# An expert loop rotated by one unit, and a gather in two fp32r passes

**Trace summary.** The page is one execution under the profiler, slowest core; times in us unless marked ns, Lnnn a source line. Parts: engine busy times, 40 slices in busy tenths (PEclk is TensorE's granted clock), DMA queues, the critical chain, the costliest instruction groups (busy, mean ns, idle before and its releaser), DMA issues.

```text
span 1851.9 us, 20762 instructions
## 1 busy us (share of the span) xinstructions
PE 1608.9 (87%) x7602; PEld 1306.7 (71%) x7603; DVE 1261.1 (68%) x934; ACT 989.5 (53%) x776; POOL 84.0 (5%) x65
## 2 busy tenths in 40 slices
PE   1466899998977999998997997997997997997997
PEld 1334678886766788886885885885885885885885
DVE  8995554546545445444885885885885886786786
ACT  5232443335442434434774774774774774775774
POOL 5650000000000000000000000000000000000000
PEclk9877999998987999999998998998998998999999
DMA  5038546554512355553995995996996897897792
GB/s 117 1 49 257 178 148 203 183 182 144 164 45 91 114 184 198 183 187 119 376 376 188 357 372 212 362 373 220 349 372 234 322 374 259 291 379 284 292 365 93
DMA packets 189323, 425.72 MB, mean 230 GB/s; under 512 B 15360, under 2 KB 18432, under 8 KB 189184
## 3 DMA queue, kind: packets, MB, share of 16 engines
q1 hardware_dynamic: 188640, 421.99, 65.2%
q0 software_dynamic: 576, 2.10, 0.3%
HBM read 418.55 MB, written 1.05 MB: 227 GB/s over the span
## 4 chain that ended last, share of the span: by engine, by line
PE 76%; DVE 10%; issue 7%; ACT 5%; SPq 1%; DMA 1%; ACTq 0%; POOL 0%; DVEq 0%; POOLq 0%
PE ps L1195 23%; PE ps L1197 23%; PE ps L1196 23%; ACT high L547 3%; PE ps L1489 2%; PE ps L1238 2%; PE ps L1455 2%; DVE low L930 1%; DVE s_ring L894 1%; DVE s_ring L890 1%; DVE s_work L894 1%; SPq L357 1%; DVE s_work L890 1%; DVE xn L998 1%; DVE x L1000 1%
## 5 line engine op out<-in xcount | busy, mean ns | idle before, releaser
L930 DVE TENSOR_TENSOR low<-raw,high 128x2048 fp32r<-128x2048 f32 x393 | 895.6, 2291 | 425.2 <-ACT high L547 424.7
L547 ACT ACTIVATE high<-raw 128x2048 fp32r<-128x2048 f32 x393 | 750.8, 1916 | 397.5 <-PE ps L1197 381.3
L1195 PE MATMUL ps<-high,xT_hi 128*128 128x512 f32 x1376 | 553.6, 402 | 51.0 <-issue 39.1
L1196 PE MATMUL ps<-low,xT_hi 128*128 128x512 f32 x1376 | 545.2, 396 | 0.0
L1197 PE MATMUL ps<-high,xT_lo 128*128 128x512 f32 x1376 | 544.7, 396 | 0.0
L1195 PEld LDWEIGHTS ps<-high,xT_hi 128*128 128x128 f32 x1376 | 264.4, 192 | 111.4 <-issue 41.5
L1197 PEld LDWEIGHTS ps<-high,xT_lo 128*128 128x128 f32 x1376 | 264.1, 192 | 57.0
L1196 PEld LDWEIGHTS ps<-low,xT_hi 128*128 128x128 f32 x1376 | 264.7, 192 | 53.8
L1195 PE MATMUL ps<-high,hidT_hi 128*128 128x512 f32 x592 | 231.2, 391 | 1.0 <-DVE hidT_lo L948 1.0
L1197 PE MATMUL ps<-high,hidT_lo 128*128 128x512 f32 x592 | 230.4, 389 | 0.0
L1196 PE MATMUL ps<-low,hidT_hi 128*128 128x512 f32 x592 | 230.3, 389 | 0.0
(11 more groups left out here) (273 smaller groups left out, 839.1 us busy)
## 6 DMA issues: line engine op xcount, KB each, us to landing
raw<-in_moe_w SPq DMA_DIRECT2D x336, 1024.0 KB, 6.6
raw<-in_ffn_w SPq DMA_DIRECT2D x31, 1024.0 KB, 5.1
raw<-in_s_w_glu SPq DMA_DIRECT2D x8, 1024.0 KB, 9.8
raw<-in_w_kv SPq DMA_DIRECT2D x8, 1024.0 KB, 5.0
raw<-in_w_q SPq DMA_DIRECT2D x4, 1024.0 KB, 5.1
raw<-in_w_o SPq DMA_DIRECT2D x4, 1024.0 KB, 5.0
raw<-in_ffn_w SPq DMA_DIRECT2D x4, 512.0 KB, 4.5
x<-in_x SPq DMA_DIRECT2D x1, 1024.0 KB, 6.1
```

The source lines that it names most:

```text
L547: nc.scalar.activation(high[:, n % SPLIT, :], raw[:, n % RING, :], ACT.Copy)\
L930: TT(low[:, n % SPLIT, :], raw[:, n % RING, :], high[:, n % SPLIT, :].bitcast(F32), ALU.subtract)\
L1195: mm(out, left[0], right[0], start=first, stop=False)
L1196: mm(out, left[0], right[1], start=False, stop=False)
```

**Timings so far.**

- time, median of three runs (lowest to highest): 1847.71 us (1846.97 to 1850.75)
- span of the profiled execution: 1851.9 us
- PE (TensorE matmul) busy: 1608.9 us, 87%
- DVE (VectorE) busy: 1261.1 us, 68%
- ACT (ScalarE) busy: 989.5 us, 53%
- chain that ended last: PE 76%, DVE 10%, issue 7%, ACT 5%
- one expert of one block (1567 to 1711 us): PE 128.77, DVE 109.60, ACT 92.18 us busy in 144 us
- granted TensorE clock in that expert: 0.95 of full speed

**Computes.**

```python
def moe_swiglu(h, w_router, b_router, w1, w3, w2):
    logits = jnp.dot(t, w_router).astype(jnp.float32) + b_router.astype(jnp.float32)
    top_v, top_e = lax.top_k(logits, MOE_TOPK)
    top_w = jax.nn.softmax(top_v, axis=-1)
    ...
    def expert_block(args):
        xb, e = args
        return jnp.dot(jax.nn.silu(jnp.dot(xb, w1[e])) * jnp.dot(xb, w3[e]), w2[e])

    yb = lax.map(expert_block, (xin, blk_e)).reshape(total, D)
    out = jnp.zeros((N + 1, D), t.dtype).at[row_tok].add(
        (yb.astype(jnp.float32) * row_w[:, None]).astype(t.dtype))
```

**Patch.** The loop over the experts has `E - 1` turns, and the last expert stands behind it. An expert is split into `begin` (gather of a second block, unit 0 up to its gate and product) and `rest` (units 1 to 6, and the gather of the next expert's first block). `begin` of the next expert is issued between `rest` and `combine` of this one. The transposes of the weighted one-hots, which stood at the head of the loop, go into unit 3 (`turn`). The tokens are multiplied by their gain and split into a high and a low fp32r part once, ahead of the loop, and each gather is two fp32r passes; what it leaves in PSUM is split directly.

```diff
+FIRST_UP = 3
+TURN = 3
+assert ORDER[FIRST_UP] == ("w3", 0, 1)
...
-        xn = sb("xn", [P, NT, D])
+        xg_hi = sb("xg_hi", [P, NT, D], F32R)
+        onehot = sb("onehot", [P, NT, S], F32R)
+        xg_lo = sb("xg_lo", [P, NT, D], F32R)
...
# ScalarE
+            def swiglu(base, i, walk, order, at0, units, blocks, steps, scaled=False, turn=None):
...
-                for j in range(units + 1):
+                for j in steps:
                     if j >= 1:
                         walk.upto(min(at[("w1", j, 0)] + SPLIT if j < units else end, end))
...
                     if j < units:
                         walk.upto(min(at[("w1", j, 1)] + SPLIT, end))
                         used(at[("w1", j, 1)], i)
...
                             nc.scalar.activation(gate_sb[b][:, 0:w], ps[:, b, 0:w], ACT.Silu,
                                                  scale=rstd[:, b:b + 1] if scaled else 1.0)\
                                 .then_inc(sem("gate_ready"), one)
+                    if j == TURN and turn:
+                        turn()
...
+            def rest(i, blocks, last=False):
+
+                def turn_weights():
+                    act.wait_ge(sem("weighted_T"), i + 1)
+                    nc.scalar.activation(weightedT, ps[:, 0, :].rearrange("p (t s) -> p t s", t=BLOCKS), ACT.Copy)\
+                        .then_inc(sem("weightedT_ready"), 1)
+
+                walk = expert_pieces(make_high, i, FIRST_UP + SPLIT - 2)
+                swiglu(i * STEPS + FFN_STEPS, i, walk, ORDER, MOE0, UNITS, blocks, range(1, UNITS + 1),
+                       turn=turn_weights)
+                if not last:
+                    high_of_first_block(i + 1)
+                    walk.upto(MOE0 + PER_EXPERT + SPLIT)
+                used(MOE0 + PER_EXPERT - 1, i)
                 for half in range(2):
                     for b in range(blocks):
-                        last = nc.scalar.activation(y_rows[:, b, half * BK:(half + 1) * BK],
+                        done = nc.scalar.activation(y_rows[:, b, half * BK:(half + 1) * BK],
                                                     ps[:, 4 + 2 * b + half, :], ACT.Copy)
-                    last.then_inc(sem("y_rows"), 1)
+                    done.then_inc(sem("y_rows"), 1)
...
# VectorE
+            for t in range(NT):
+                dve.wait_ge(sem("xg_high"), t + 1)
+                TT(xg_lo[:, t, :], xg_full[:, t, :], xg_hi[:, t, :].bitcast(F32), ALU.subtract)\
+                    .then_inc(sem("xg_ready"), 1)
...
+            with dve.Fori(0, E - 1) as i:
+                by_blocks(dve, i, rest)
+                by_blocks(dve, i + 1, begin)
+                add_up(i)
+                weighted_one_hots(i + 1)
+                one_hots(i + 2)
+            by_blocks(dve, E - 1, lambda i, blocks: rest(i, blocks, last=True))
+            add_up(E - 1)
...
# TensorE, in swiglu
                     if j < units:
                         if j >= 1:
                             pe.wait_ge(sem("gate_ready"), after(base, j - 1, blocks - 1, blocks))
+                        if turn and j == TURN + 1:
+                            pe.wait_ge(sem("weightedT_ready"), i + 1)
                         up_half(range(blocks), lhs, at[("w1", j, 0)], 0, i)
...
                     if j < units and width(order, j, units) == BK:
-                        if j == 0:
-                            up_banks_free()
+                        if turn and j == TURN:
+                            pe.wait_ge(sem("gate_ready"), after(base, j, blocks - 1, blocks))
+                            turn()
                         for k in range(2):
                             up_half([2 + b for b in range(blocks)], lhs, at[("w3", j, k)], k, i)
...
# TensorE, the gather and the loop
-                        last = mm(ps[:, 2 * b + half, k * P:(k + 1) * P],
-                                  xn[:, t, kt * P:(kt + 1) * P], onehot[:, t, b * P:(b + 1) * P],
-                                  start=(t == 0), stop=(t == NT - 1))
+                        for part in range(2):
+                            last = mm(ps[:, 2 * b + half, k * P:(k + 1) * P],
+                                      xg[part][:, t, kt * P:(kt + 1) * P], onehot[:, t, b * P:(b + 1) * P],
+                                      start=(t == 0 and part == 0), stop=(t == NT - 1 and part == 1))
...
+            def begin(i, blocks):
+
+                if blocks == BLOCKS:
+                    for half in range(2):
+                        gather_half(i, 1, half)
+                    pe.wait_ge(sem("xTe_ready_1"), i + 1)
                 else:
-                    by_blocks(pe, i, gather_end(0))
+                    pe.sem_inc(sem("gathered_1"), 1)
+                pe.wait_ge(sem("xTe_ready_0"), i + 1)
+                swiglu(i * STEPS + FFN_STEPS, i, ORDER, MOE0, UNITS, blocks, token_block, range(1), None)
...
-            gather_first(0, 0)
-            gather_first(0, 1)
-            by_blocks(pe, 0, gather_end(1))
-            with pe.Fori(0, E) as i:
-                pe.wait_ge(sem("xTe_ready"), (i + 1) * BLOCKS)
-                pe.wait_ge(sem("weighted_ready"), NT * i + NT)
-                for b in range(BLOCKS):
-                    for t in range(NT):
-                        last = nc.tensor.transpose(ps[:, 3, b * S + t * P:b * S + (t + 1) * P],
-                                                   weighted[:, t, b * P:(b + 1) * P], ident[:])
-                last.then_inc(sem("weighted_T"), 1)
-                by_blocks(pe, i, hidden)
-                by_blocks(pe, i + 1, gather_end(1))
+            for half in range(2):
+                gather_half(0, 0, half)
+            by_blocks(pe, 0, begin)
+            with pe.Fori(0, E - 1) as i:
+                by_blocks(pe, i, rest)
+                by_blocks(pe, i + 1, begin)
                 by_blocks(pe, i, combine)
+            by_blocks(pe, E - 1, lambda i, blocks: rest(i, blocks, last=True))
+            by_blocks(pe, E - 1, combine)
```

More of the change, by code:

```diff
@@ L153, in trunk @@
         x = sb("x", [P, NT, D])
-        xn = sb("xn", [P, NT, D])
+        with nc.sbuf_tensor("xn", [P, NT, D], F32) as xn:
+            pass
+        xg_hi = sb("xg_hi", [P, NT, D], F32R)
         gain_a = sb("gain_a", [P, D])
@@ L202, in trunk @@
         mix_at = sb("mix", [P, NT * D])
-        late = sb("late", [P, 7900])
+        late = sb("late", [P, 7232])
+        onehot = sb("onehot", [P, NT, S], F32R)
+        xg_lo = sb("xg_lo", [P, NT, D], F32R)
         ps = ctx.enter_context(nc.psum_tensor("ps", [P, 8, BK], F32))
@@ L260, in trunk @@
         xTe = [t[:].rearrange("p (b k s) -> p b k s", b=BLOCKS, s=P) for t in (xT_hi, xT_lo)]
-        tmpTe = view(late, 2048, BLOCKS, KT, P)
+        xg = [xg_hi, xg_lo]
+        xg_full = view(late, 4096, NT, D)
         y_rows = view(late, 4096, BLOCKS, D)
-        onehot = view(late, 6144, NT, S)
-        weighted = view(late, 6656, NT, S)
-        weightedT = view(late, 7168, BLOCKS, S)
+        weighted = view(late, 6144, NT, S)
+        weightedT = view(late, 6656, BLOCKS, S)
         def bcast_last(ap, n):
@@ L275, in by_blocks @@
         def by_blocks(eng, i, steps):
-            tokens = eng.value_load(count[0:1, bass.ds(i, 1)], min_val=0, max_val=S)
+            at = slice(i, i + 1) if isinstance(i, int) else bass.ds(i, 1)
+            tokens = eng.value_load(count[0:1, at], min_val=0, max_val=S)
             with eng.If(tokens > P):
@@ L318, in upto, with expert_pieces @@
                 self.at = max(self.at, min(n, self.end))
-        def expert_pieces(make, i):
-            return Splitter(make, MOE0 + SPLIT, MOE0 + PER_EXPERT + SPLIT, i)
+        def expert_pieces(make, i, at):
+            return Splitter(make, MOE0 + at, MOE0 + PER_EXPERT + SPLIT, i)
         block = ctx.enter_context(nc.Block())
@@ L509, in _ @@
             gain(gain_a, "gain_3_in", a["norms"][1, 1:2, :], "added_0")
-            gain(gain_b, "gain_4_in", a["norms"][1, 3:4, :], "added_1")
+            gain(gain_b, "gain_x_in", a["norms"][1, 2:3, :], "added_1")
+            gain(gain_a, "gain_4_in", a["norms"][1, 3:4, :], "added_2")
         @block.scalar
@@ L563, in high_of @@
                 nc.scalar.activation(dst, src, ACT.Copy).then_inc(sem(ready), 1)
-            def swiglu(base, i, walk, order, at0, units, blocks, scaled=False):
+            def swiglu(base, i, walk, order, at0, units, blocks, steps, scaled=False, turn=None):
                 one, at = BLOCKS // blocks, {q: at0 + c for c, q in enumerate(order)}
                 end = at0 + len(order)
-                for j in range(units + 1):
+                for j in steps:
                     if j >= 1:
@@ L670, in _ @@
             act.wait_ge(sem("rstd_ready"), 1)
-            swiglu(0, 0, pieces, FFN_ORDER, FFN0, FULL + 1, NT, scaled=True)
+            swiglu(0, 0, pieces, FFN_ORDER, FFN0, FULL + 1, NT, range(FULL + 2), scaled=True)
             load_root_table()
@@ L742, in _, with high_of_first_block @@
             root()
```

(138 more changed lines are left out.)

**Predicted.** The prediction took TensorE to bound the kernel within an expert, with its idle time at the turn between experts. It summed 1847.7 - 8 - 2.5 + 10 + 38 = 1885 us, range 1846 to 1904 us.

**Outcome.** The kernel now needs 1.3% more time.

| | kernel before | changed kernel |
|---|---|---|
| time, median | 1847.34 us (4 runs, 1846.87 to 1850.75) | 1873.57 us (4 runs, 1871.47 to 1875.19) |
| span of the profiled execution | 1851.9 us | 1870.9 us |

The ratio is 1.0134 with a 95% interval of 1.0109 to 1.0158: the change costs 26 us.

A forecast was written before the change was run, and what follows sets the result against it.

The forecast's parts named there:

- The starving: In unit 3 TensorE waits for ScalarE's copy, then the first w3 piece's high and low parts: 4.8 us per expert, 38 us.
- The loss isn't made up, as TensorE is the slower walker: Within an expert TensorE is busy 128.8 us against VectorE's 109.6 us, so the time lost in unit 3 stays lost.
- The rotation and the rest: At the turn between experts the rotation hides only the 1.1 us wait on y's copy: -8; ninth gather -2.5, extra work +10.
- The gather of a ninth, empty expert goes: The gather for an expert past the last is no longer made, which saves 2.5 us.
- The added branch and a second restart: At each turn, a branch over a two-block `begin` and another restart of TensorE cost about 1 us.
- branches of ScalarE and VectorE: So far hidden under TensorE's own gap, they can now show in unit 0; this gives the range its upper part.
- The waits on issue belong to the back edge and to the branch: The 6.5 us waits before unit 0 belong to the sequencer at these two places; both branches stay, so the waits stay.
- The turn into the second expert: Only 0.51 us of issue there, so 6.5 us isn't fixed; if six or seven such waits vanish, 45 us go, about 1840 us.
- The splitting of the tokens: The extra splitting of the tokens costs 3 us once.

**Why the prediction was right, and where it wasn't.**

The forecast was 1885 us, slower, in a range of 1846 to 1904 us; the changed kernel took 1873.57 us against 1847.34 us. The main cause of the loss is the wait that was forecast: ScalarE waits for the transposes of the weights in unit 3 before it has made the high part of the next weight piece, so TensorE stands for that piece in every expert, 4.81 us, and runs on at half clock for a while. Making the two w3 pieces ahead of that wait, one line, brought the changed kernel to 1818.15 us, 55 us less; the same line was worth 64 us (1913.55 against 1849.6 us) in the kernel before with nothing but the transposes moved. That the forecast lies so near is in part luck: two of its terms were wrong by 30 and 17 us, in opposite directions.

**The starving, forecast at 8 x 4.8 = 38 us.** The mechanism and the length were right: TensorE waited 4.81 us, eight times, 38.5 us in all. The term was too small by its second half. After each wait TensorE ran seven to twelve matmuls at 0.43 us instead of 0.23 us, 1.7 us on average, so 8 x 6.5 = 52 us; measured by taking it out it was 55 us, of which 38.5 us waiting and 16.2 us busy time.

**The loss isn't made up, as TensorE is the slower walker.** Right. With the wait taken out a turn of one block fell from 143.2 to 136.6 us, by the whole of the wait and its slow restart.

**The rotation and the rest, forecast at +10 - 8 - 2.5, about nothing.** This step failed. It let the waits on issue of the kernel before stand, 64.4 us over its seven turns; with those of the added branch in them they fell to 47.6 us. With the starving out, the change gains 29 us on the kernel before, and moving the transposes alone gains nothing (1849.6 us), so the rotation, with the last expert behind the loop, the gather and the split that come with it, is worth about 30 us; how that divides is read from traces alone. By the traces a turn of one block went from 141.2 to 136.6 us: 1.7 us less wait on issue (9.7 to 8.0 us, of which up to 0.6 us comes back ahead of unit 0 in some turns), 1.1 us for the copies of y, 0.7 us for a low part in unit 0, 0.4 us of issue before the gather, and 129.1 - 128.0 = 1.1 us less busy time at a lower clock. Beyond the regular turns, the last expert, which now stands behind the loop, had 0.62 us of issue where an expert in the loop had 8.0, another 7 us; this hangs on its standing behind the loop, and no run puts it back. Of all that only the 1.1 us was in the forecast.

**The gather of a ninth, empty expert goes, forecast as 2.5 us gained.** Wrong. That gather lay where TensorE would else wait:

```profile
1844.12 0.65 PE L1251 MATMUL ps<-ident,late 128*128 128x128 f32 x4 [2.28 <-DVE late L962]
1846.30 0.80 PE L1207 MATMUL ps<-high,hidT_hi 128*128 128x512 f32 x1 [1.53 <-DVE hidT_lo L946]
...
1855.50 3.70 PE L1510 MATMUL ps<-late 128*128 128x512 f32 x8 [0.69 <-ACT late L765]
```

From the last matmul of w3 to the last combine it is now 1855.50 - 1841.45 = 14.1 us, with a slow restart behind the waits, and was 1836.46 - 1825.43 = 11.0 us with the gather in it: 3 us lost.

**The added branch and a second restart, about 1 us a turn.** Right in the sum, and by luck: TensorE waited 0.3 to 0.5 us ahead of unit 0 in three of the regular turns and not at all in the others, where it came back at full clock, and once 6.2 us, in the turn into the second expert; 7.4 us over seven turns. Nor did branches of ScalarE and VectorE show in unit 0.

**The waits on issue belong to the back edge and to the branch.** Wrong as to the price. With every branch kept but only the code for one block in the loop, all waits on issue of TensorE were gone; with that code twice they were 0.4 to 3.6 us, and with the two-block copy 8.0 us. They go with the length of the code in the loop and with the packets of instructions loaded in a turn (10, 2 and none). The turn into the second expert, with 0.51 us in the kernel before, was a sign that the branch has no fixed price; the forecast named it and let the price stand.

**The splitting of the tokens, 3 us once.** Of the right size. From the first matmul for the logits to the first of unit 0 it took 607.87 - 579.11 = 28.8 us before and 608.32 - 577.43 = 30.9 us after, although the four transposes, about 1.0 us, have left this stretch: 2.1 us in all, or about 3 us of longer work. But only 0.4 us of it stands ahead of the routing, where VectorE makes the low parts; the rest lies behind, in the gather and the splitting of what it leaves.

The errors of the two larger terms went against each other: the gain of the rotation was missed by about 30 us, and the starving was taken 17 us too low. What was forecast 37 us slower came out 26 us slower.

**What to carry to other kernels.**

When a wait is put into an engine's program, look at what that engine would have made next for somebody else, and at who reads it first: an engine that waits for the end of a stretch can't feed the start of the next one. Give it the work that is already possible ahead of the wait. And in a loop whose turns begin with a wait on issue, count the code that lies in it, taken or not, before looking for the price of the branch.

**What the runs showed of the hardware that wasn't expected.**

- A loop of TensorE with a branch over a code copy that wasn't taken waited about 8 us a turn (changed kernel), 10.3 us (transposes alone moved), 0.4 to 3.6 us (two equal one-block copies) and nothing (one copy, branches kept). The instruction queue moved 95, 99, 50 and 28 packets, and in a regular turn 10, 10, 2 and none. The expert behind the loop had 0.62 us with the same branch. Where the edge lies, and why the first turns differ (0.51 us into the second expert before, 6.2 us after), stays open.
- After the same idle time of 4.81 us TensorE ran seven or eight, once twelve, matmuls at 0.43 us in one kernel and nine to thirteen in another. A wait of one length cost 6.6 us a turn in one (143.2 to 136.6 us), and in the other 64 us over eight experts by the medians (8.0 us each), 54 us by the two profiled executions. What sets the number of slow matmuls stays open.
- The gather in twice as many fp32r matmuls of 128 columns ran at 0.11 us each (1569.49 to 1569.60 us), about the spacing of the float32 ones before (2.05 us for 16 records, two for each matmul): the two passes cost no more than the float32 product.
